# Sample-sequence state products in pairs, by row and column groups of TensorE, with float32 old states and eight state buffers

## What was changed

- **Sample sequences in pairs.** After steps 1, 3, 5 and 7 of the v_a steps, TensorE handles two sequences. The stacked rows of k and v now have a sequence's four heads in four groups of 32 partitions, and the outer products use one row group for each head, into four PSUM banks. The eight sequences make two groups of four (GRP is 4 again, now 32 // 8).
- **Old states in float32.** The old state isn't split. One float32 matmul for each head multiplies 32 query columns, of which 8 are this sequence's and the rest zero, into one column group of one bank, for all sequences. A later copy and four float32 matmuls with the identity (eight with the selection matrix before) put the outputs in place.
- **Eight state buffers**, one for each sequence, loaded three at the end of the z_b steps and the rest in the first three v_a steps. The state update of sequence c - 2 stands in VectorE's iteration c, between the weight split and the eviction.
- **v's transposes.** 40 VectorE block transposes of 32 x 32 blocks take the place of 24 TensorE transposes and their six PSUM copies.
- **Early weights.** The first weight unit and the rank weights are issued from ScalarE's queue, not SyncE's; the matmuls before the first weights are three of 384 columns, not two of 512.

```diff
-        v_x = at("v_stacked", M0 + 4 * slot, [P, KE, DEC_B, 4, DEC_L])
-        k_x = at("k_stacked", M0 + slot, [P, HB, DEC_B, 4, DEC_L])
+        v_x = at("v_stacked", M0 + 4 * slot, [P, DEC_B, DV // P, HB, 4, DEC_L])
+        k_x = at("k_stacked", M0 + slot, [P, DEC_B, HB, 4, DEC_L])
...
-        q_x = at("q_among_zeros", M0 + 7 * slot, [P, HB, QW + P], F32R)
-        oq = at("o_old_states", M0 + 4 * slot, [P, EB])
+        q_x = at("q_among_zeros", M0 + 7 * slot, [P, HB, DEC_B, BLK])
+        oq = at("o_old_states", M0 + 5 * slot + 2 * TB, [P, DEC_B // GRP, DV])
...
-        VT_BANKS = ((6, 7), (2, 3), (6, 7))
+        VT_STEPS = (4, 4, 8, 8, 8, 8)
...
# SyncE
-            sp.dma_start(raw[:, 0, 0:WAVE], A["w_units"][0][:, 0:WAVE]).then_inc(w_first, 16)
...
-            sp.dma_start(raw[:, 0, WAVE:UK], A["w_units"][0][:, WAVE:UK]).then_inc(raw_loaded[0], 16)
-            sp.dma_start(wr_raw[:], A["w_alr"]).then_inc(alrw_loaded, 16)
...
# ScalarE
+            act.dma_start(raw[:, 0, 0:WAVE], A["w_units"][0][:, 0:WAVE]).then_inc(w_first, 16)
+            act.dma_start(raw[:, 0, WAVE:UK], A["w_units"][0][:, WAVE:UK]).then_inc(raw_loaded[0], 16)
+            act.dma_start(wr_raw[:], A["w_alr"]).then_inc(alrw_loaded, 16)
             act.wait_ge(att_zeroed, 1)
...
-            def old_state_hi(b):
...
             for b, s in enumerate(range(S_ZA, S_U)):
-                if b == 0:
-                    old_state_hi(DEC_B - 1)
                 split_hi(s)
                 if b == 0:
+                    act.wait_ge(oq_done, DEC_B)
+                    act.activation(oq[:].rearrange("p g n -> p (g n)"), bank[2][:, :], ACT.Copy).then_inc(oq_copied, 1)
                     root(2, tmp[:, 2, :], tmp[:, 2, :])
...
# VectorE
+            def v_to_tokens(n):
+
+                ct, pf = n // 4, n % 4
+                dst = v_t[:, ct // 4, :] if ct < SEQ // BLK else v_ts
+                rows = slice(BLK * (ct % 4), BLK * (ct % 4) + BLK)
+                dve.transpose(dst[rows, :].rearrange("p (i f) -> p i f", f=P)[:, :, BLK * pf:BLK * pf + BLK],
+                              v_sb[BLK * pf:BLK * pf + BLK, :, BLK * ct:BLK * ct + BLK]).then_inc(vt_ready, 1)
...
             def new_state(b):
 
                 dve.wait_ge(kv_done, b + 1)
-                dve.wait_ge(old_lo, 2 * b + 2)
+                dve.wait_ge(oq_done, b + 1)
                 for h in range(HB):
-                    kv = bank[4 + h // 2][:, DV * (h % 2):DV * (h % 2) + DV]
-                    st_t.up(dve.scalar_tensor_tensor(s0[:, b % 4, h, :], s0[:, b % 4, h, :],
+                    kv = bank[4 + h][:, DV * (b % 2):DV * (b % 2) + DV]
+                    st_t.up(dve.scalar_tensor_tensor(s0[b][:, h, :], s0[b][:, h, :],
                                                      decays[:, h, DDEC + b:DDEC + b + 1], kv, ALU.mult, ALU.add))
 
-            def old_state_lo(b):
...
             for c, s in enumerate(range(S_VA, S_ZA)):
-                if c:
-                    old_state_lo(c - 1)
                 split_lo(s)
+                if c >= 2:
+                    new_state(c - 2)
                 sums(s)
                 acc_t.up(dve.tensor_tensor(va_sb[:, c, :], bank[s % 2][:, 0:T], r, ALU.mult))
-                if c:
-                    new_state(c - 1)
...
# TensorE
-            for n in range(2):
-                pe.matmul(bank[7][:, :], att1[:, 0, :], att1[:].rearrange("p h t -> p (h t)"), start=True, stop=True)
+            for n in range(3):
+                pe.matmul(bank[7][:, 0:3 * P], att1[:, 0, :], att1[:, 0:3, :].rearrange("p h t -> p (h t)"), start=True,
+                          stop=True)
...
-                if 2 <= t <= 4:
+                if t == 5:
+                    pe.wait_ge(x_lo_parts, 6)
+                    pe.wait_ge(kdt_copied, 2)
                     pe.wait_ge(att_copied, 7)
-                    if t == 4:
-                        pe.wait_ge(vt_copied, 2)
-                    to_tokens(v_sb, t - 2, VT_BANKS[t - 2], vt_done)
...
-            def sequence(b):
...
+            def sequences(b0):
+
+                for b in (b0, b0 + 1):
+                    for h in range(HB):
+                        rows = slice(BLK * h, BLK * h + BLK)
+                        m = pe.matmul(bank[4 + h][:, DV * (b % 2):DV * (b % 2) + DV], kx_t[rows, b, :], vx_t[rows, b, :],
+                                      start=True, stop=True)
+                    m.then_inc(kv_done, 1)
+                for b in (b0, b0 + 1):
+                    pe.wait_ge(s0_loaded[b], 16)
+                    for h in range(HB):
+                        m = pe.matmul(bank[2][BLK * h:BLK * h + BLK, DV * (b // GRP):DV * (b // GRP) + DV], q_x[:, h, b, :],
+                                      s0[b][:, h, :], start=b == 0, stop=b % GRP == GRP - 1, skip_group_check=True)
+                    m.then_inc(oq_done, 1)
 
             for c, s in enumerate(range(S_VA, S_ZA)):
                 step(s, xhi, xlo)
...
+                if c == 1:
+                    pe.wait_ge(xt_copied, 6)
+                    pe.wait_ge(ps_copied, 2)
+                    pe.wait_ge(op_copied, 4)
+                    pe.wait_ge(q_ready, GRP)
+                if c % 2:
+                    if c > 1:
                         pe.wait_ge(st_ready, HB * (c - 1))
-                    sequence(c - 1)
+                    sequences(c - 1)
 
             for b, s in enumerate(range(S_ZA, S_U)):
                 step(s, xhi, xlo)
                 if b == 0:
                     pe.wait_ge(sq_ready, 2)
-                    sum_partitions(bank[7][:, 0:T], v_sum[:, :]).then_inc(sum_done, 1)
-                    pe.wait_ge(st_ready, HB * (DEC_B - 1))
-                    sequence(DEC_B - 1)
+                    pe.wait_ge(oq_copied, 1)
+                    sum_partitions(bank[2][:, 0:T], v_sum[:, :]).then_inc(sum_done, 1)
                 if b == 1:
 
-                    pe.wait_ge(oq_copied, 2)
+                    part = bank[3][:, :].rearrange("p (i g h t) -> p i g h t", i=2, g=2, h=HB)
                     for i in range(KE):
-                        m = pe.matmul(bank[6][:, DEC * i:DEC * i + DEC], oq[:, P * i:P * i + P],
-                                      con[:, C_SEL:C_SEL + DEC], start=False, stop=True, skip_group_check=True)
+                        pe.matmul(part[:, i % 2, :, i // 2, :], v_ts[:, P * i:P * i + P], att_s[:, i // 2, :],
+                                  start=i == 0, stop=False, skip_group_check=True)
+                    for i in range(2):
+                        for g in range(2):
+                            m = pe.matmul(bank[3][:, P * (2 * i + g):P * (2 * i + g) + P], oq[:, g, P * i:P * i + P], ident,
+                                          start=False, stop=True, skip_group_check=True)
                     m.then_inc(o_done, 1)
```

More of the change, by code:

```diff
@@ L42 @@
 MID = BLK // 2 - 1
-QR = 2 * DEC_L
-GRP = 4
+GRP = BLK // DEC_L
 S_K = 0
@@ L62 @@
 C_GPRE, C_GV, C_GO, C_BA, C_GPOST, C_PARAMS = 0, KX, KX + KE, KX + 2 * KE, KX + 2 * KE + HB, 2 * KX + 2 * KE + HB
-C_ID, C_ONE, C_ATT, C_ATS, C_RESET, C_SEL = 0, P, 2 * P, 3 * P, 3 * P + DEC, 3 * P + DEC + T
-C_CONSTS = C_SEL + DEC
+C_ID, C_ONE, C_ATT, C_ATS, C_RESET = 0, P, 2 * P, 3 * P, 3 * P + DEC
+C_CONSTS = C_RESET + T
 class Tally:
@@ L172, in build @@
         mlo = at("m_lo", M0 + 20 * KB, [P, KX, T], F32R)
-        vx_t = at("v_stacked_rows", Y0, [P, 2, EB], F32R)
-        kx_t = at("k_stacked_rows", Y0 + 8 * KB, [P, 2, HB * DK], F32R)
+        vx_t = at("v_stacked_rows", Y0, [P, DEC_B, DV], F32R)
+        kx_t = at("k_stacked_rows", Y0 + 8 * KB, [P, DEC_B, DK], F32R)
         v_ts = at("v_tokens_dec", Y0 + 12 * KB, [DEC, EB])
@@ L184, in build @@
         wr = at("w_alr_scaled", Y0 + 27 * KB, [P, KX, BLK])
-        s0 = at("state_dec", Y0 + 24 * KB, [P, 4, HB, DV])
+        s0 = [at(f"state_dec{b}", o, [P, HB, DV]) for b, o in
+              enumerate((M0, M0 + 4 * KB, M0 + 4 * slot, Y0 + 17 * KB, *(Y0 + o * KB for o in (24, 28, 32, 36))))]
         o_sq = at("o_sq", Y0, [P, HB, 2, T])
@@ L212, in col, with new_tokens @@
             return par[:, c + i:c + i + 1]
+        def new_tokens(x):
+            return x[:, :, SEQ:T].rearrange("p h (b t) -> p b h t", t=DEC_L)
         bank = [ctx.enter_context(nc.psum_tensor(f"bank{b}", [P, 512], F32)) for b in range(8)]
-        VT_BANKS = ((6, 7), (2, 3), (6, 7))
+        VT_STEPS = (4, 4, 8, 8, 8, 8)
         OP_BANKS = ((6, 7), (2, 3))
@@ L253, in build @@
         kdt_done, kdt_copied = sem("kdt_done"), sem("kdt_copied")
-        vt_done, vt_copied = sem("vt_done"), sem("vt_copied")
+        vt_ready = sem("vt_ready")
         x_hi_parts, x_lo_parts = sem("stacked_rounded"), sem("stacked_split")
@@ L258, in build @@
         op_done, op_copied = sem("o_prompt_done"), sem("o_prompt_copied")
-        q_zeroed = sem("q_zeroed")
-        old_hi, old_lo = sem("old_state_hi"), sem("old_state_lo")
+        q_zeroed, q_ready = sem("q_zeroed"), sem("q_among_zeros_ready")
```

(157 more changed lines are left out.)

3 lines of the change are left out of this document (removed).

## What the kernel has to compute

```python
def gla(q, k, v, log_a, s0):
    ...
    def step(S, inp):
        qb, kb, vb, ab = inp
        ...
        b = jnp.cumsum(ab.astype(jnp.float32), axis=-2)
        q_t = qb * jnp.exp(b)
        k_t = kb * jnp.exp(-b)
        att = jnp.where(mask, jnp.einsum('bhtd,bhsd->bhts', q_t, k_t), 0.0)
        o = jnp.einsum('bhts,bhsv->bhtv', att, vb) + jnp.einsum('bhtd,bhdv->bhtv', q_t, S)
        b_last = b[..., -1:, :]
        k_d = kb * jnp.exp(b_last - b)
        S = jnp.exp(b_last[..., 0, :])[..., None] * S + jnp.einsum('bhsd,bhsv->bhdv', k_d, vb)
        return S, o

def layer(x, p, s0, g_pre, w_in, g_v, w_s, b_s, w_a2, b_a, g_o, w_pa, w_pb, w_o, g_post, w_pg, w_pe):
    xn = rms_norm(x, g_pre)
    u_a, v_a, z_a, q_b, k_b, v_b, z_b, a_lr, m_a, m_b = split_cols(xn @ w_in)
    ...
    o, s_new = gla(q, k, v, log_a.reshape(B, L, HB, DK), s0)
    y_b = rms_norm(o, g_o).reshape(B, L, E_B) * jax.nn.silu(z_b)
    ...
```

## Where the time went without the edit

| | before |
| --- | --- |
| median of three runs | 992.32 us (990.43 to 992.75) |
| the profiled execution's own time | 992.51 us |
| its span in the trace | 990.8 us |
| TensorE matmul busy | 984.6 us (99%), 6684 instructions |
| VectorE busy | 530.6 us (54%) |
| ScalarE busy | 414.3 us (42%) |
| GpSimd busy | 107.7 us (11%) |
| HBM traffic over the span | 157 GB/s |
| chain of waits that ended last | TensorE 99% |

### Its profile

One profiled execution on the slowest core, in us unless ns is written; L12 is line 12 of the kernel. 1 busy time (PEld: TensorE's weight loads), 2 busy tenths in 40 slices (PEclk: granted clock), 3 DMA queues, 4 the chain that ended last, 5 costly groups with the idle time before them and its releaser, 6 DMA issues.

```text
span 990.8 us, 17402 instructions
## 1 busy us (share of the span) xinstructions
PE 984.6 (99%) x6684; PEld 971.5 (98%) x6684; DVE 530.6 (54%) x691; ACT 414.3 (42%) x514; POOL 107.7 (11%) x102
## 2 busy tenths in 40 slices
PE   9999999999999999999999999999999999999998
PEld 7999999999999999999999999999999999999998
DVE  6857634236674568644454444445445444596442
ACT  7445335433344334534344343444433333364331
POOL 0000001101115354000000000000001323100000
PEclk9999999999999999999999999999999999999999
DMA  9535423355745334544443544444447444435541
GB/s 324 207 107 173 150 101 129 128 185 184 233 165 169 119 123 134 161 158 149 148 148 132 164 148 148 148 148 148 148 150 268 148 152 146 146 125 192 176 167 40
DMA packets 52902, 155.80 MB, mean 157 GB/s; under 512 B 6208, under 2 KB 17280, under 8 KB 52864
## 3 DMA queue, kind: packets, MB, share of 16 engines
q1 hardware_dynamic: 39824, 140.52, 42.5%
q10 hardware_dynamic: 13040, 14.75, 4.4%
HBM read 147.65 MB, written 7.60 MB: 157 GB/s over the span
## 4 chain that ended last, share of the span: by engine, by line
PE 99%; DMA 0%; ACT 0%; DVE 0%; SPq 0%; issue 0%; DVEq 0%; ACTq 0%
PE bank L1112 29%; PE bank L1113 28%; PE bank L1114 28%; PE bank L1165 1%; PE bank L1168 1%; PE bank L1174 1%; PE bank L1409 1%; PE bank L1406 1%; PE bank L1412 1%; PE bank L1290 1%; PE bank L1281 1%; PE bank L1201 1%; PE bank L1138 0%; PE bank L1139 0%; PE bank L1140 0%; PE bank L1352 0%
## 5 line engine op out<-in xcount | busy, mean ns | idle before, releaser
L636 DVE TENSOR_TENSOR w_lo<-w_raw,w_hi 128x1024 fp32r<-128x1024 f32 x252 | 314.4, 1251 | 384.1 <-ACT w_hi L343 216.8
L1112 PE MATMUL bank<-x_hi,w_hi 128*128 128x320 f32 x1216 | 378.2, 311 | 0.0
L1113 PE MATMUL bank<-x_lo,w_hi 128*128 128x320 f32 x1216 | 375.9, 309 | 0.0
L1114 PE MATMUL bank<-x_hi,w_lo 128*128 128x320 f32 x1216 | 375.8, 309 | 0.0
L343 ACT ACTIVATE w_hi<-w_raw 128x1024 fp32r<-128x1024 f32 x148 | 155.8, 1058 | 263.3 <-PE bank L1114 251.0
L1112 PEld LDWEIGHTS bank<-x_hi,w_hi 128*128 128x128 f32 x1216 | 228.4, 188 | 0.8 <-issue 0.2
L1113 PEld LDWEIGHTS bank<-x_lo,w_hi 128*128 128x128 f32 x1216 | 228.4, 188 | 0.2
L1114 PEld LDWEIGHTS bank<-x_hi,w_lo 128*128 128x128 f32 x1216 | 228.4, 188 | 0.0
L540 ACT ACTIVATE w_hi<-w_raw 128x1024 fp32r<-128x1024 f32 x96 | 101.7, 1059 | 104.9 <-PE bank L1114 104.9
L1112 PE MATMUL bank<-m_hi,w_hi 128*128 128x320 f32 x448 | 138.4, 309 | 0.0
L1114 PE MATMUL bank<-m_hi,w_lo 128*128 128x320 f32 x448 | 138.4, 309 | 0.0
(11 more groups left out here) (232 smaller groups left out, 986.2 us busy)
## 6 DMA issues: line engine op xcount, KB each, us to landing
w_raw<-in_w_units SPq DMA_DIRECT2D x259, 512.0 KB, 3.3
state_dec<-in_s ACTq DMA_DIRECT2D x8, 512.0 KB, 5.9
out_st_dec<-state_dec ACTq DMA_DIRECT2D x8, 512.0 KB, 4.5
h<-in_x_t ACTq DMA_DIRECT2D x4, 640.0 KB, 6.3
out_y<-pe_out ACTq DMA_DIRECT2D x16, 160.0 KB, 2.1
x_sb<-in_x_t SPq DMA_DIRECT2D x7, 320.0 KB, 8.4
w_raw<-in_w_units SPq DMA_DIRECT2D x2, 256.0 KB, 4.2
out_st_prompt<-state ACTq DMA_DIRECT2D x1, 512.0 KB, 3.0
```

Of the source, the lines that this page charges most:

```text
L636: dve.tensor_tensor(wlo[:, q], raw[:, q], whi[:, q].bitcast(F32), ALU.subtract).then_inc(lo_ready, 1)
L1112: pe.matmul(acc, h, hi[:, k0 + k, :], start=first and k == 0, stop=False)
L1113: pe.matmul(acc, h, lo[:, k0 + k, :], start=False, stop=False)
L1114: m = pe.matmul(acc, l, hi[:, k0 + k, :], start=False, stop=last and k == UK - 1)
```

## Measured

Change in run time: +0.91%.

| | before | after |
| --- | --- | --- |
| median (runs) | 992.54 us (4) | 1001.95 us (4) |
| ratio to before, 95% interval | | 1.0091 (1.0076 to 1.0106) |
| span of the profiled execution | 990.8 us | 1000.6 us |

The change makes the kernel 0.9% slower, 9.4 us by the medians.

A forecast was written before the change was run, and what follows sets the result against it. TensorE was taken to bound the kernel. Savings of about 12.7 us against 14.6 of added waiting gave net plus 2, with some 1 us more possible from slower matmuls: 995 us, range 988 to 1002.

The forecast's parts named there:

- 4.2 us on each stop: Before pairs two, three and four: TensorE waits for state updates behind the weight split, about 4.2 us each, 12.7 together.
- Some 1 us: Matmuls after long stops of TensorE: may run slower, adding some 1 us more.
- 8 for the pairs: Sample work: eight sequences at 1.8 us, 14.4, become four pairs at 1.6, 6.4; 8 us saved.
- 3 for v's transposes: The 24 transposes of v on TensorE, 2.1 us for the first 16, go to VectorE: 3 us saved.
- 1 for the old-state outputs: Gathering the old-state outputs on TensorE, 1.9 us, halves: 1 us saved.
- 0.7 for the start: Start of the kernel: earlier first weights save 0.7 us, called an estimate.
- The copy of the old-state outputs: Waiting added to TensorE: this copy adds some 1.9 us, once.
- the room it was given: VectorE: said to have room for the 24 transposes of v taken from TensorE.
- The strongest way to the other side: States updated early enough that TensorE doesn't stop: the savings stand alone, 980 us; chance of faster 0.17.

The follow-up runs named there:

- two other kernels with the same instructions at the start: Changed kernel with both updates right behind each pair, 982.88 us; and that kernel with three TensorE stops put back one step earlier, 1003.61 us.
- the stops elsewhere: Against the kernel with both updates right behind each pair: three TensorE stops put back one step earlier, where no grouped products follow; 1003.61 us, ratio to before 1.0096.
- two matmuls of 512 columns at the start: Against the kernel with both updates right behind each pair: two matmuls of 512 columns before the first weights, not three of 384; 980.72 us, single run.

## Afterwards

### Why the prediction was right, and where its sizes were off

The forecast was 995 us, somewhat slower than the kernel before, with the range ending at 1002; the kernel takes 1001.95. The direction and the mechanism held; one term was far too small. That the time still lies in the range, by 0.05 us, is luck, and the direction itself had been given a chance of only 0.40: the likeliest outcome by the prediction, 0.43, was a time within 0.3% of the kernel before.

1. **Main cause: TensorE stops three times for a state update that stands behind the weight split.** A pair of sequences uses the PSUM banks (the memory that TensorE writes to) of the pair before. It must wait until VectorE has read them, and the update of that pair's second state sits in VectorE's iteration of the step that has just ended, behind a weight subtraction that can't begin earlier. The prediction read this from the order of the code and put 4.2 us on each stop: the ScalarE half of the weight split, which begins when the step ends, its VectorE half of 1.23 us and four updates that take 1.65 together. The trace has 4.0 us of wait three times. Counted as the prediction did, from 0.15 us behind the start of the last matmul, where the next would have followed, it is 4.2. With the two updates of a pair moved into the iteration right behind it, and nothing else, the kernel took 982.88 us, 19.1 less than the changed kernel and 1.1% under the kernel before, and the three stops were gone.

2. **The mis-sized term: the low clock behind the stops.** "Some 1 us" was put on slower matmuls, without a working; it is 6.7 us. In each stop, or right behind it, the granted clock fell from 1.00 to 0.50, the lower of two levels, 1.2 GHz: the pairs then took 2.59, 2.39 and 2.59 us, not 1.44, and the projections came 0.8 us apart in threes, not 0.44. With the same three stops put where only projections follow, the low clock cost about 7 us; with the stops gone and every grouped product kept, the clock stayed at 1.00 around the pairs. It is the standing still that brings it here, and not the grouped products. The Trainium skill, "TensorE: Matmul & The Clock Gate", Part 1, says that the throttled level is the default and that activity releases it; the traces agree, in that three of three stops of 4 us were followed by a stretch at 0.50, and the one of 1.8 us was not. (The last section has a fall of the clock that no standing explains.) The whole price of a stop was here 4.1 us of standing and 2.2 behind it on average, 1.5 to 2.8 behind a single one.

3. **The savings were right.** 12.7 us were forecast: 8 for the pairs, 3 for v's transposes, 1 for the old-state outputs, 0.7 for the start. The two traces show 7.9, 2.6, 0.8 and 1.3, together 12.6, of which the 1.3 at the start is chance in part (point 6). Without the three stops the kernel is 10.9 us faster than before by the medians (993.82 and 982.88, on one chip) and 9.7 by the spans of the two traces, and it still has a stop of 1.8, so 11.5 to 12.7 are won. Both sizes behind the 8 us held: a sequence took 1.8 us before, and a pair, 1.44 us from its first product to the next projection, takes 1.63 with the 0.1 us of gap ahead of it and the 0.1 by which that projection starts slower, where 1.6 was put. The price of the float32 products in column groups came from another product of that form in the same kernel, 75 ns for an instruction of 320 columns; the new ones of 256 columns take 1.00 us for 16, 63 ns each. The Trainium skill, "TensorEngine Tiling (Array Packing)", Key Properties, says that different tiles can load weights and multiply in parallel; the trace agrees: eight outer products in row groups take 0.44 us, where four in one row group took 0.66.

4. **The copy of the old-state outputs** was put at 1.9 us and stops TensorE for 1.8 us.

5. **VectorE had the room it was given.** The 40 transposes take 17.4 us there (0.44 each) and no matmul waits for one; with the stops removed they were all still in place.

6. **The start: a size within what was seen, and the wrong reason.** The 0.7 us for earlier first weights had no working behind it. The first weights are asked for earlier, at 0.82 us where it was 1.73, but the first projection starts at 6.14 us, as before at 6.13. ScalarE issues three transfers, 0.41 to 0.45 us each, ahead of its table load, which moves from 0.82 to 2.23 us. Its first rounding of x, which the first projection needs, moves from 3.37 to 4.91, but not by that: ScalarE is ready at 3.72 and waits 1.2 us more for the parameters, which land 3.6 us after they were asked for, where it was 2.1. They were asked for at 1.26 us both times, now with one transfer of weights ahead of them and another beside them; that these held them up is likely and was not tested. The gain, 1.4 us by the end of the first projections, came from matmuls that ran at full pace from the first one on. In two other kernels with the same instructions at the start they didn't, and the gain there was 0.3 and 0.5 us.

The strongest way to the other side, states updated early enough that nothing stops and 980 us, is what the kernel with early updates came to: 982.88, with the 1.8 us stop left in it.

### What to carry to other kernels

Where an engine runs without a gap, look for each new wait at what its releaser has queued ahead of it: here two lines of order on VectorE decide between 0.9% slower and 1.1% faster. Price a stop of TensorE by its length and by the matmuls that run slowly behind it: for the stops of 4 us here half as much again, for the one of 1.8 us nothing. Work shared in pairs doubles the time between rounds but makes the last item of a round the one that the next waits for, so do all items of a round as early as their inputs allow.

### What the runs showed of the hardware that was not expected

The clock also fell where TensorE never stood. During the attention products of the first z_b step, matmuls of 64 and 128 columns, and into the projections behind them, the granted clock was 0.50 for some 3 us in the kernel before, with TensorE busy in every one of those microseconds:

```profile
139.00:140.00 1.00, 1.00 (x9) 1.00 0.01 4
140.00:141.00 1.00, 1.00 (x6) 0.74 0.00 0
141.00:142.00 1.00, 1.00 (x5) 0.50 0.00 0
...
144.00:145.00 1.00, 1.00 (x9) 1.00 0.00 0
```

The instructions there are the same in all five kernels, but the stretch from the first of these products to the end of the next step took 17.04 us before, 18.54 in the changed kernel, 17.04 with early updates, 18.50 with the stops elsewhere and 15.51 with two matmuls of 512 columns at the start, where the clock stayed at 1.00. In the changed kernel the clock was at 0.50 for 6.8 us there. So a difference of up to 3 us between single traces of this kernel can come from there, and is no effect of a change. What decides how long the clock stays low there is open. Whole executions differ alike: of seven of the kernel before, the one with a mean granted clock of 1.000 took 990.65 us, and the five with 0.997 took 993.70 to 994.78; in which stretch these lost their clock is not known.
